# The side product behind the feed-forward stage, and a norm's token factor on the products

**Profiler page.** The page is one execution under the profiler, slowest core; times in us unless marked ns, Lnnn a source line. Parts: engine busy times, 40 slices in busy tenths (PEclk is TensorE's granted clock), DMA queues, the critical chain, the costliest instruction groups (busy, mean ns, idle before and its releaser), DMA issues.

```text
span 3385.6 us, 40955 instructions
## 1 busy us (share of the span) xinstructions
PE 3118.2 (92%) x17164; PEld 2531.2 (75%) x17164; DVE 1543.5 (46%) x1625; ACT 748.7 (22%) x961; POOL 1123.8 (33%) x525
## 2 busy tenths in 40 slices
PE   6998998998879899899699999999899999999869
PEld 5877876777668687787376688787788888888647
DVE  3134428428733422924666611443553154255466
ACT  1011225212222122511244410111211011001241
POOL 2232220126442232034133344453243344434323
PEclk8999999999989899999899999999899999999979
DMA  6210111332131011112111111112211111111212
GB/s 233 69 32 13 39 34 46 128 120 92 56 132 34 14 35 45 61 38 106 68 44 38 38 50 52 39 50 95 80 43 50 50 50 44 50 50 50 75 44 75
DMA packets 59239, 208.10 MB, mean 61 GB/s; under 512 B 5856, under 2 KB 7648, under 8 KB 59104
## 3 DMA queue, kind: packets, MB, share of 16 engines
q1 hardware_dynamic: 42240, 143.15, 12.7%
q10 hardware_dynamic: 16864, 62.97, 5.0%
HBM read 188.27 MB, written 17.83 MB: 61 GB/s over the span
## 4 chain that ended last, share of the span: by engine, by line
PE 53%; issue 23%; DVE 11%; POOL 8%; ACT 2%; DMA 2%; POOLq 0%; ACTq 0%; DVEq 0%; SPq 0%
PE ps L533 43%; POOL w_hi L467 5%; POOL w_lo L469 4%; DVE Sb L1723 3%; PE ps L787 2%; PE ps L954 1%; PE ps L699 1%; DMA modfirst<-modw 1%; DVE stage L1814 1%; PE ps L560 1%; DVE ST L1666 1%; PE ps L808 1%; PE ps L616 1%; DVE stage L1829 1%; PE ps L825 1%
## 5 line engine op out<-in xcount | busy, mean ns | idle before, releaser
L467 POOL TENSOR_TENSOR w_hi<-raw,pool_zero 128x1024 fp32r<-128x1024 f32 (+2 forms) x242 | 455.4, 1882 | 2158.4 <-PE ps L533 2085.7
L469 POOL TENSOR_TENSOR w_lo<-raw,w_hi 128x1024 fp32r<-128x1024 f32 (+2 forms) x242 | 633.5, 2618 | 19.0
L533 PE MATMUL ps<-h_hi,w_hi 128*128 128x512 f32 (+1 forms) x1832 | 497.3, 367 | 43.0 <-ACT QK L1076 13.8
L533 PE MATMUL ps<-g_hi,w_hi 128*128 128x512 f32 x1568 | 492.2, 395 | 21.6 <-DVE g_lo L1549 14.2
L533 PE MATMUL ps<-g_lo,w_hi 128*128 128x512 f32 x1568 | 484.8, 390 | 0.0
L533 PE MATMUL ps<-g_hi,w_lo 128*128 128x512 f32 x1568 | 484.1, 390 | 0.0
L533 PE MATMUL ps<-h_hi,w_lo 128*128 128x512 f32 (+1 forms) x1832 | 474.8, 355 | 0.0
L533 PE MATMUL ps<-h_lo,w_hi 128*128 128x512 f32 (+1 forms) x1832 | 474.5, 355 | 0.0
L533 PEld LDWEIGHTS ps<-h_hi,w_hi 128*128 128x128 f32 x1832 | 305.6, 191 | 117.4 <-issue 47.3
L533 PEld LDWEIGHTS ps<-g_hi,w_hi 128*128 128x128 f32 x1568 | 294.4, 189 | 94.4 <-issue 22.9
L533 PEld LDWEIGHTS ps<-g_lo,w_hi 128*128 128x128 f32 x1568 | 295.5, 188 | 62.1
(11 more groups left out here) (310 smaller groups left out, 3388.3 us busy)
## 6 DMA issues: line engine op xcount, KB each, us to landing
raw<-s SPq DMA_DIRECT2D x226, 512.0 KB, 3.5
modring<-modw ACTq DMA_DIRECT2D x32, 512.0 KB, 4.5
xin<-xT ACTq DMA_DIRECT2D x1, 5120.0 KB, 16.5
x_saved<-Y ACTq DMA_DIRECT2D x1, 5120.0 KB, 16.5
xin<-x_saved ACTq DMA_DIRECT2D x1, 5120.0 KB, 17.6
modfirst<-modw SPq DMA_DIRECT2D x4, 1024.0 KB, 11.0
modfirst<-modw ACTq DMA_DIRECT2D x4, 1024.0 KB, 19.3
x_saved<-Y ACTq DMA_DIRECT2D x1, 4096.0 KB, 11.7
```

Source lines behind the costliest of these rows:

```text
L467: G.tensor_tensor(w_hi[s][:, :n], raw[s][:, :n], zero.to_broadcast([P, n]), ALU.add).then_inc(hi_done, 1)
L469: G.tensor_tensor(w_lo[s][:, :n], raw[s][:, :n], w_hi[s][:, :n].bitcast(F32), ALU.subtract)\
L533: last = T.matmul(ps[:, o + c0:o + c0 + size], wt[s][:, kk], xx[:, k, t0:t0 + size], start=(x == 0 and n == 0), stop=(x == k_n - 1 and n = ...
```

**Timings so far.**

| what | value |
|---|---|
| time, median of 3 | 3387.96 us |
| profiled execution | 3387.45 us, span 3385.6 us |
| TensorE matmuls busy | 3118.2 us, 92% of the span |
| VectorE, ScalarE, GpSimd busy | 46%, 22%, 33% |
| 3200 to 3290 us: TensorE busy, mean granted clock | 47.74 us of 90, 0.73 |
| 3290 to 3380 us: TensorE busy, mean granted clock | 88.89 us of 90, 1.00 |

**Task.**

```python
def rms_norm(x, g):
    xf = x.astype(jnp.float32)
    y = xf * lax.rsqrt(jnp.mean(xf * xf, axis=-1, keepdims=True) + RMS_EPS) * g.astype(jnp.float32)
    return y.astype(x.dtype)
...
    x = x + rms_norm(hid @ w_down[l], g_ffn_post[l])

    ple_gate = jax.nn.sigmoid(rms_norm(x, g_ple_gate[l]) @ w_ple_gate[l])
    ple = rms_norm(p[l].astype(x.dtype) @ w_ple_proj[l], g_ple_post[l])
    x = x + ple_gate * ple
```

**Change tried.** The side product runs directly behind the feed-forward product; its input and the saved stream are loaded during the last feed-forward product. All three sums of squares are turned sums, with the root and the reciprocal on 128 x 8 elements, and matmuls spread the result over the partitions. The gate product runs on the tile without its token factor; VectorE multiplies the factor onto each product block, and ScalarE then takes the sigmoid from memory. The first two gate blocks run woven with the sums of squares (`first_pair`).

```diff
+        p_raw = at("p_raw", 3072, [P, 2, SEQ])
+        p_lo = at("p_lo", 3072, [P, 2, SEQ], F32R)
+        p_hi = at("p_hi", 5120, [P, 2, SEQ], F32R)
+        x_kept = at("x_kept", 8192, [P, KD, SEQ])
...
-            sumsq_added(2, sq_g[:, 0, :])
-            sumsq(34)
-            for n in range(8):
-                slab(G_PLEP + n, n % 2, p_hi, p_lo, 2, SEC, 2, SPLITS["p"] if n == 0 else None)
-            gemm(G_PLEG, 2, g_hi, g_lo, SEC, 2, SPLITS["h4"])
-            sumsq_added(3, C2[:, 8, :])
-            with pe.Fori(1, 4) as j:
+            for n in range(2):
+                slab(G_PLEP + n, n, p_hi, p_lo, 2, SEC, 2, SPLITS["p"] if n == 0 else None)
+            pe.wait_ge(sq_added, 2)
+            token_means(sq_g[:, 0, :], True, True)
+            for n in range(2, KD):
+                slab(G_PLEP + n, n % 2, p_hi, p_lo, 2, SEC, 2)
+                if n == 2:
+                    spread_inverse(3, 6)
+            first_pair(G_PLEG, g_hi, g_lo, "h4", 40)
+
+            def ple_scale(k):
+
+                if k == 0:
+                    pe.wait_ge(sq_added, 3)
+                    token_means(C2[:, 8, :], True, True)
+                if k == 4:
+                    spread_inverse(5, 4)
+
+            slab(G_PLEG + 2, 0, g_hi, g_lo, KD, SEC, 2, first=True, bank=6,
+                 between=lambda k: spread_inverse(4, 4) if k == 0 else None)
+            slab(G_PLEG + 3, 1, g_hi, g_lo, KD, SEC, 2, between=ple_scale)
+            with pe.Fori(2, 4) as j:
                 for s in range(2):
                     slab(j * 2 + (G_PLEG + s), s, g_hi, g_lo, KD, SEC, 2)
...
+                if f == FF_GROUPS - 1:
+                    act.wait_ge(slab_done, gf + 16)
+                    act.dma_start(p_raw[:], pT.rearrange("k p t -> p k t")).then_inc(tab_in, 16)
+                    act.dma_start(x_kept[:], x_saved.rearrange("k p t -> p k t")[:, :, CTX:]).then_inc(xr_in, 16)
...
+            ple(0)
+            ple(1)
+            roots(26)
+            ple(2)
+            behind = {0: (3, 4), 1: (5,), 2: (6, 7)}
+            for k in range(KD):
+                act.wait_ge(xn_ready, 24 + k + 1)
+                if k == 3:
+                    act.wait_ge(slab_done, G_PLEP + KD)
+                A.activation(g_hi[:, k, :], B2[:, k, :], ACT.Copy, scale=vcol("g_ple_gate", k)).then_inc(sp_hi, 1)
+                square(k, B2[:, k, :])
+                for n in behind.get(k, ()):
+                    ple(n)
+            roots(34)
+            keep_scale(4)
             for n in range(KD):
-                evac(G_PLEP + n, C2[:, n, :], SEQ, 2)
...
+            inverse_columns(5)
             dve.wait_ge(xr_in, 64)
...
+            dve.wait_ge(rs_ready, 3)
+            for k in range(KD + 1):
+                if k < KD:
+                    own.link(V.scalar_tensor_tensor(B2[:, k, :], B2[:, k, :], vcol("g_ffn_post", k),
+                                                    ps[:, 6 * BANK:8 * BANK], ALU.mult, ALU.mult))
+                    V.tensor_tensor(B2[:, k, :], B2[:, k, :], x_kept[:, k, :], ALU.add).then_inc(xn_ready, 1)
+                if k:
+                    dve.wait_ge(sp_hi, SPLITS["h4"] + k)
+                    V.scalar_tensor_tensor(g_lo[:, k - 1, :], B2[:, k - 1, :], vcol("g_ple_gate", k - 1),
+                                           g_hi[:, k - 1, :].bitcast(F32), ALU.mult, ALU.subtract).then_inc(sp_lo, 1)
+            inverse_columns(6)
+            dve.wait_ge(scale_ready, 2)
+
+            def gate_input(n):
+
+                dve.wait_ge(slab_done, G_PLEG + n + 1)
+                dve.wait_ge(evac_done, G_PLEG + n)
+                b = 6 * BANK if n == 2 else n % 2 * 2 * BANK
+                V.tensor_tensor(gates[n % 3], ps[:, b:b + SEQ], token_scale[:], ALU.mult).then_inc(evac_done, 1)
+
+            gate_input(0)
+            gate_input(1)
             for k in range(1, KD):
                 add_square(k, 48)
-            rsqrt(7, rs)
+            gate_input(2)
+            inverse_columns(7)
+            dve.wait_ge(rs_ready, 5)
             for n in range(KD):
-                own.link(V.scalar_tensor_tensor(C2[:, n, :], C2[:, n, :], vcol("g_ple_post", n), rs, ALU.mult, ALU.mult))
-                dve.wait_ge(evac_done, G_PLEG + n + 1)
-                own.link(V.tensor_tensor(C2[:, n, :], C2[:, n, :], T2[:, n % 2, :], ALU.mult))
+                own.link(V.scalar_tensor_tensor(C2[:, n, :], C2[:, n, :], vcol("g_ple_post", n), ps[:, 4 * BANK:6 * BANK],
+                                                ALU.mult, ALU.mult))
+                dve.wait_ge(gate_ready, n + 1)
+                own.link(V.tensor_tensor(C2[:, n, :], C2[:, n, :], gates[n % 3], ALU.mult))
                 V.tensor_tensor(B2[:, n, :], B2[:, n, :], C2[:, n, :], ALU.add).then_inc(out_ready, 1)
+                if n + 3 < KD:
+                    gate_input(n + 3)
```

More of the change, by code:

```diff
@@ L95 @@
 _at = 0
-for _name in ("h0", "h1a", "h1b", "h2", "rnn", "h4"):
+for _name in ("h0", "h1a", "h1b", "h2", "rnn"):
     TEMPS[_name] = _at
@@ L235, in build_kernel @@
         pb = at("pb", 28672 + 2080, [P, SEQ + 16])
-        p_hi = at("p_hi", W_T2, [P, 2, SEQ], F32R)
-        p_lo = at("p_lo", W_T2 + 2048, [P, 2, SEQ], F32R)
+        p_raw = at("p_raw", 3072, [P, 2, SEQ])
+        p_lo = at("p_lo", 3072, [P, 2, SEQ], F32R)
+        p_hi = at("p_hi", 5120, [P, 2, SEQ], F32R)
+        x_kept = at("x_kept", 8192, [P, KD, SEQ])
         raw = [at(f"raw{s}", W_RING + 1024 * s, [P, KD * P]) for s in range(2)]
@@ L312, in build_kernel @@
         sq_added, y_added = sem("sq_added"), sem("y_added")
+        gate_ready = sem("gate_ready")
         inv_ready, rs_ready, scale_ready = sem("inv_ready"), sem("rs_ready"), sem("scale_ready")
@@ L920, in _, with sums_of_squares @@
                 pe.wait_ge(std_ready, 1)
-            def sumsq(base_k):
+            def sums_of_squares():
                 for k in range(KD):
-                    sq = T2[:, k % 2, :] if base_k == 16 else C2[:, 8 + k, :]
-                    pe.wait_ge(stat_sq, {16: 8, 25: 24, 34: 40}[base_k] + k + 1)
+                    sq = T2[:, k % 2, :]
+                    pe.wait_ge(stat_sq, 8 + k + 1)
                     for t0, c0, size in SEC:
@@ L931, in sumsq @@
                     last.then_inc(stat_used, 1)
[L933 to L941, removed]
+            sums_of_squares()
             def rnn_gate_maps(c):
@@ L1052, in _, with hidden_square_at @@
                 gemm(gf + 16, 8, r_hi, r_lo, SEC, 2, SPLITS[f"hid{f}"])
-            sumsq_added(2, sq_g[:, 0, :])
-            sumsq(34)
-            for n in range(8):
-                slab(G_PLEP + n, n % 2, p_hi, p_lo, 2, SEC, 2, SPLITS["p"] if n == 0 else None)
-            gemm(G_PLEG, 2, g_hi, g_lo, SEC, 2, SPLITS["h4"])
-            sumsq_added(3, C2[:, 8, :])
-            with pe.Fori(1, 4) as j:
+            for n in range(2):
[17 more added lines that the diff above has]
+            with pe.Fori(2, 4) as j:
                 for s in range(2):
                     slab(j * 2 + (G_PLEG + s), s, g_hi, g_lo, KD, SEC, 2)
+        gates = [T2[:, 0, :], ffc[:], fft[:]]
+        def hidden_square_at(k):
+            return 1 + k % 2 if k else 0
         def xcols(l):
@@ L1366, in _, with square, hidden_square @@
                     .then_inc(std_ready, 1)
[L1369 to L1382, removed]
+            def square(k, src):
+                A.activation(C2[:, 8 + k, :], src, ACT.Square).then_inc(stat_sq, 1)
+            def hidden_square(k):
+                A.activation(sq_g[:, hidden_square_at(k), :], B2[:, k, :], ACT.Square).then_inc(stat_sq, 1)
             def std(used, dst):
@@ L1388, in std @@
                 A.activation(dst, ps[:, 4 * BANK:6 * BANK], ACT.Sqrt, bias=vcol("eps", 1)).then_inc(std_ready, 1)
-            squares(16, lambda k: Y[:, k, CTX:], lambda k: act.wait_ge(xn_ready, 8 + k + 1))
+            for k in range(KD):
+                act.wait_ge(xn_ready, 8 + k + 1)
+                if k >= 2:
+                    act.wait_ge(stat_used, 8 + k - 1)
+                A.activation(T2[:, k % 2, :], Y[:, k, CTX:], ACT.Square).then_inc(stat_sq, 1)
             act.dma_start(x_saved.rearrange("k p t -> p k t")[:, :, CTX:], Y[:, :, CTX:]).then_inc(xs_out, 16)
@@ L1498, in _ @@
                     A.activation(r_hi[:, c, :], fft[:], ACT.Copy).then_inc(sp_hi, 1)
+                if f == FF_GROUPS - 1:
+                    act.wait_ge(slab_done, gf + 16)
+                    act.dma_start(p_raw[:], pT.rearrange("k p t -> p k t")).then_inc(tab_in, 16)
+                    act.dma_start(x_kept[:], x_saved.rearrange("k p t -> p k t")[:, :, CTX:]).then_inc(xr_in, 16)
                 for n in range(KD):
+                    if f == FF_GROUPS - 1 and n == 2:
+                        act.wait_ge(tab_in, 160)
+                        highs("p", 2, lambda k: p_raw[:, k, :], lambda k: p_hi[:, k, :], lambda k: None)
                     if f == 0:
@@ L1508, in _, with ple @@
                             act.wait_ge(acc_used, 8 * (f - 1) + n)
```

(33 more changed lines are left out.)

**Estimate beforehand.** TensorE, unfed between feed-forward and gate product, was taken as the bound: first pair from 3232 to 3270 us, matmuls ending near 3345, plus 15.3 us of output, span near 3360 us. Predicted 3362 us, range 3352 to 3373.

**Effect.** New time over old: 0.9955, so close to no change.

The kernel after takes 3374.88 us (median of 5, 3371.31 to 3378.75) against 3390.95 us before (5 runs, 3386.73 to 3393.80). The ratio is 0.9955, with a 95% interval of 0.9941 to 0.9970: it is faster by 16 us, about six tenths of what was forecast. The profiled execution has a span of 3376.9 us and is the slowest of the five.

A forecast was written before the change was run, and what follows sets the result against it.

The forecast's parts named there:

- TensorE is fed where it stood still: Between feed-forward and gate product, 3198.9 to 3289.8 us: TensorE idles for most of 91 us, which the change fills.
- the side product at 21.8 us of the old 91 us: Between feed-forward and gate product: the side product needs only 96 matmuls at 0.227 us, 21.8 us; the rest is two norms.
- The first pair was forecast to start after 33 us: Start of the gate product: the first gate pair waits for both its weight splits and starts near 3232 us.
- The two splits: Weight splits ahead of the first gate pair: 4.3 us each, the first starting at 3222 us, with some sharing against VectorE.
- VectorE's own last split tile: Norm ahead of the gate product: VectorE starts at about 3211 us; its 24 operations at 1.23 us last until about 3240 us.
- The first pair was forecast at 38 us: First two gate blocks: 21.8 us of matmuls, 14.7 us of turned sums, about 1.5 us of lower clock, ending at 3270 us.
- the lower clock behind the pause: Start of the first gate pair: the lower clock after the pause costs about 1.5 us.
- the eight turned sums: Woven into the first gate pair: eight turned sums cost 14.7 us.
- From the first pair to the last matmul: Rest of the gate product: six blocks 65.3 us, one turned sum and two spreads 5.7 us, about 3 us wait; ends near 3345 us.
- a wait of about 3 us for the side product's summed squares: Gate product after the first pair: TensorE waits about 3 us for the side product's summed squares.
- The output was forecast at 15.3 us: End of the kernel: three outputs of three operations stand behind the last gate block, 15.3 us against 6.7 us before.
- The other way out that was named: First gate pair: pauses hold the clock low throughout, 36.5 us become 73 us, time about 3399 us; slower given 0.03.

**Why the prediction was right in its direction and wrong in its size.**

The forecast was 3362 us, 26 us faster, with a range of 3352 to 3373 us; 3374.88 us was measured, 16 us faster. The main cause of the gain is the one it named: TensorE is fed where it stood still. The gate product starts 35.0 us behind the feed-forward product instead of 90.9 us. The larger part of this, 32.2 of 55.9 us, is the side product (`p @ w_ple_proj`), which now runs inside the norm's wait. With the side product and its loads moved and all else as before, the gate product started after 58.7 us and the kernel took 3366.94 us, ratio 0.9935 (0.9920 to 0.9949).

The forecast put the side product at 21.8 us of the old 91 us, and the rest down to the two norms. That reading was too small. In the kernel before, the stretch from its first matmul to the gate product was 42.3 us (3247.48 to 3289.79), by TensorE's timeline:

```profile
3247.48 1.19 PE L533 MATMUL ps<-p_hi,w_hi 128*128 128x512 f32 x2 [9.14 <-DVE p_lo L1549]
...
3268.77 1.19 PE L533 MATMUL ps<-p_hi,w_hi 128*128 128x512 f32 x2 [14.10 <-ACT C L1076]
...
3289.79 0.73 PE L533 MATMUL ps<-g_hi,w_hi 128*128 128x512 f32 x2 [1.75 <-POOL w_lo L469]
```

For 14.1 us of it TensorE waited until ScalarE, which was splitting the normed tile, copied the first two blocks out of PSUM. The move took that wait away too.

The rest of the change (sums of squares taken turned, by matmuls that put tokens on partitions, and the token factor multiplied onto the gate blocks) brought nothing on balance and cost the stage 5.6 us (164.1 to 169.7): it shortened the wait by another 23.7 us (58.7 to 35.0), and lengthened the gate product by 20.8 us (98.6 to 119.4) and the output by 8.6 us.

Step by step, in times from the end of the feed-forward product (the first pair is the first two gate blocks, run woven with eight turned sums):

- The first pair was forecast to start after 33 us, bound by the second of two weight splits on GpSimd, not by VectorE. It started after 35.0 us, and the wait ended with that split. The two splits were priced at 4.3 us each with some sharing; they took 5.2 and 6.2 us, because GpSimd and VectorE held each other up. This is 2 us of the miss. VectorE's own last split tile was forecast 41 us behind the feed-forward product and came after 48 us, for the same reason, but off the path.
- The first pair was forecast at 38 us and took 39.1 us. That is close partly by luck: the lower clock behind the pause cost 2.7 us (12 matmuls in 5.46 us, where the 0.227 us that one takes at the higher clock make 2.7 us) instead of the 1.5 us allowed, and the eight turned sums took 13.6 us in the chain instead of 14.7 us.
- From the first pair to the last matmul 75 us were forecast (the terms listed make 74); it took 80.3 us. **This is the term that failed.** The forecast had "a wait of about 3 us for the side product's summed squares", and nothing for the lower clock behind that wait. In the trace the wait is 5.1 us, the turned sum behind it takes 3.58 us where the same instructions took 1.84 us in the first pair, and the next 24 matmuls 8.0 us, where 24 at 0.227 us make 5.4 us: 9.4 us in place of 3. From 3300.51 to 3308.50 us the granted clock was 0.50. With the sum read four depth steps later in the same block, the pause was gone and the stage 9.3 us shorter (3364.47 us, ratio 0.9923).
- The output was forecast at 15.3 us in place of 6.7 us, and took 15.4 us. This was right, and its reason too: with each gate block taken directly before its output the end took 8.0 us.
- The other way out that was named, 3399 us if the lower clock held through the whole first pair, did not come: the clock was back after the first 12 matmuls of the pair.

That the wait was 5.1 us and not 3 fits VectorE's last two additions of squares, which took 2.81 and 3.25 us in place of 1.24 us. GpSimd's timeline has a weight split beside them:

```profile
3294.15 1.94 POOL L470 TENSOR_TENSOR w_hi<-raw,pool_zero 128x1024 fp32r<-128x1024 f32 x1 [8.35 <-PE ps L536]
3296.17 3.20 POOL L472 TENSOR_TENSOR w_lo<-raw,w_hi 128x1024 fp32r<-128x1024 f32 x1
```

No run moved that split, so this part is read from the trace alone.

These terms make some 8.5 us, which is the gap between the stage as forecast (from 3198.9 us, its start in the trace of before, to the forecast end of 3360 us: 161.1 us) and as measured (169.7 us). The other 4.3 us of the 12.9 us between 3362 and 3374.88 us lie outside the stage as traced. The forecast took the part ahead of the stage as it stands in the trace of before; in the traced execution of the kernel after it ended 8.3 us later, and that execution was 3.9 us slower than the median.

The time that the two engines cost each other fits the Trainium skill, "SBUF — State Buffer", section "Who interferes with whom": a VectorE instruction with two SBUF inputs contends with a GpSimd instruction that reads SBUF, for a port pair that one of them locks for its whole instruction while the other is blocked. The kernel after agrees. VectorE's timeline there:

```profile
3233.52 3.37 DVE L2107 SCALAR_TENSOR_TENSOR g_lo<-B,vec,g_hi 128x1024 fp32r<-128x1024 f32 x1
3236.82 1.27 DVE L2102 SCALAR_TENSOR_TENSOR B<-B,vec,ps 128x1024 f32<-128x1024 f32 x1
...
3245.39 1.28 DVE L2107 SCALAR_TENSOR_TENSOR g_lo<-B,vec,g_hi 128x1024 fp32r<-128x1024 f32 x1
```

and GpSimd's:

```profile
3232.60 3.21 POOL L472 TENSOR_TENSOR w_lo<-raw,w_hi 128x1024 fp32r<-128x1024 f32 x1
3235.77 2.87 POOL L470 TENSOR_TENSOR w_hi<-raw,pool_zero 128x1024 fp32r<-128x1024 f32 x1
```

The operation with two tiles in SBUF takes 3.37 us while a split runs and 1.28 us later; the one at 3236.82 us, whose second tile lies in PSUM, takes 1.27 us beside a split, as it does without one.

**What to carry to other kernels.**

When work is moved into a wait, price each further part of such a change by itself, with what it adds to the bound engine's own stream and to the end: here the move alone brought 22.6 us of the stage, and the whole change 17.0 us. Count the work by the time from its start to its end, with its waits, and not by its matmuls alone (42.3 us here, not 21.8 us).

A short wait inside TensorE's stream can cost more than its length, because the work behind it can run at the lower clock: here a wait of 5.1 us cost 9.3 us, with a granted clock of 0.50 over the next 8.0 us. So place an instruction that needs another engine's sum a few depth steps late rather than early. Transfers and splits that follow a moved stage move too: look at what they then run beside.

The rest of the change need not stay without gain. With the sum read later the stage took 160.4 us, and with the output reordered 163.1 us, both less than with the move alone (164.1 us). The two were not run together; their savings of 9.3 and 6.6 us would make a stage of about 154 us, an estimate that no run has tested.

**What the hardware showed that was not expected.**

A pause of the same length can cost very different amounts, here in the traces of two kernels. In the norm ahead of the feed-forward stage, which the change does not touch, TensorE is idle for 6.37 us in both traces and then runs the same woven pair. The same 20 us of the kernel before, placed 2 us earlier as its first matmul is (columns as above):

```profile
2389.00:2409.00 20.00, 13.75 (x76) 11.57 (x77) 19.83 (x17) 12.25 (x12) 0.00 (x0) 0.83 0.00 1
```

Before, the mean granted clock is 0.83 there; in the kernel after it is 0.50, that is the lower level of 1.2 GHz throughout, and TensorE got 48 matmuls done instead of 76. From the pair's first matmul to ScalarE's next root, at the foot of the pair, it is 35.7 us before (2393.97 to 2429.63) and 41.8 us in the kernel after (2396.07 to 2437.87), 6.1 us more. In all four traces of kernels with the moved side product twelve pairs of matmuls there ran at the lower clock and the stretch took 41.8 us; in the one of before it was three pairs. With one trace of before it stays open whether that is chance. The medians show no such lasting loss: they are 16.1, 23.6, 26.0 and 26.2 us faster than before, where the changed stage in the traces is 17.0, 22.6, 26.3 and 23.6 us shorter.

The Trainium skill ("TensorE: Matmul & The Clock Gate", section "What's actually happening") has a kernel whose number of matmuls at the lower clock, at its start, is 6, 11 or 14 from run to run. Here it is 6 or 24, behind a pause of the same length in a stage with the same code, but the two figures are of different kernels.
